# A two-layer token mixer on eight cores: weight loads cut into parts, and gate projections over all steps of the last attention head

### What does this kernel compute?

```python
def stick_breaking_attention(q, k, v):
    ...
        z = jnp.einsum("bqhd,bkhd->bhqk", q[:, q0:kend], k[:, :kend]).astype(jnp.float32) * scale
        ...
        log_beta = jax.nn.log_sigmoid(z)
        log_1m = jnp.where(mask, jax.nn.log_sigmoid(-z), 0.0)
        log_stay = lax.cumsum(log_1m, axis=3, reverse=True) - log_1m
        wts = jnp.where(mask, jnp.exp(log_beta + log_stay), 0.0)
        outs.append(jnp.einsum("bhqk,bkhd->bqhd", wts.astype(v.dtype), v[:, :kend]))
    ...
def even_mixer(h, w_in, pool_w, pool_scale, w_out):
    p = h @ w_in                                                   # (B,S,EVEN_IN)
    q, k, v, u, g = jnp.split(p, np.cumsum([SB_WIDTH, SB_WIDTH, SB_WIDTH, POOL_WIDTH]).tolist(), axis=-1)
    ...
    a = stick_breaking_attention(q.reshape(hs), k.reshape(hs), v.reshape(hs)).reshape(b, s_len, SB_WIDTH)
    po = multiscale_pool(u, pool_w, pool_scale)
    y = jnp.concatenate([a, po], axis=-1) * jax.nn.silu(g)
    return y @ w_out
```

### Which lines change?

The gate weights wg3 are loaded in eight parts, one every fourth step of head 6, where one load stood at its step 8. In head 7 every third step issues a part: four of wu[3], then pw, then four of wu[0] (these behind the values of head 6). The loads of wu[2] and wu[1] also wait for the last transposing DMA, and that of gpost for a pooling projection's end. The gate pieces are spread over all 40 steps of head 7, where its first 8 had none. For this g3s and wu[0] lie elsewhere in the on-chip memory: g3s no longer lies over the v of the head before.

```diff
@@ units_by_step
             if h == 0:
                 tgt = min(n, (cum[hs + 1] + 900 * min(hs + 1, LV) // LV) * n // (cum[-1] + 900))
-            if h == 7:
-                tgt = max(0, cum[hs + 1] - cum[LV]) * n // (cum[-1] - cum[LV])
@@ build
-        g3s = [place("g3s", [128, 512], F32, 65600 + 2048 * j) for j in range(2)]
-
-        wu = {gi: place("wu", [128, 16, 256], BF16, o) for gi, o in ((3, 28736), (0, 57408), (2, 41024), (1, 49216))}
+        g3s = [place("g3s", [128, 512], F32, 57408 + 2048 * j) for j in range(2)]
+
+        wu = {gi: place("wu", [128, 16, 256], BF16, o) for gi, o in ((3, 28736), (0, 61504), (2, 41024), (1, 49216))}
@@ tensor_program
-                        T.wait_ge(wg3_in, 16)
+                        T.wait_ge(wg3_in, 8 * 16)
...
-                    T.wait_ge(wu_in[gi], 16)
+                    T.wait_ge(wu_in[gi], 64 if gi in (3, 0) else 16)
@@ gpsimd_program
-                if hs == LV and h == 6:
-                    behind_fill(("v", 6, 3))
-                    load(wg3[:], w0g[3], wg3_in)
-                if hs == LV and h == 7:
-                    behind_fill(("v", 7, 3))
-                    load(wu[3][:], w0u[3], wu_in[3])
-                    behind_fill(("z", 7 * STEPS_A_HEAD - 1))
-                    load(wu[0][:], w0u[0], wu_in[0])
-                    load(pw[:], pw_d, pw_in)
+                if h == 6 and hs % 4 == 2 and hs < 32:
+                    p = hs // 4
+                    if p == 0:
+                        behind_fill(("v", 6, 3))
+                    load(wg3[:, 2 * p:2 * p + 2, :], w0g[3][:, 2 * p:2 * p + 2, :], wg3_in)
+                if h == 7 and hs % 3 == 2 and hs < 27:
+                    p = hs // 3
+                    if p == 0:
+                        behind_fill(("v", 7, 3))
+                    if p < 4:
+                        load(wu[3][:, 4 * p:4 * p + 4, :], w0u[3][:, 4 * p:4 * p + 4, :], wu_in[3])
+                    elif p == 4:
+                        load(pw[:], pw_d, pw_in)
+                    else:
+                        if p == 5:
+                            G.wait_ge(av_done, 7 * STEPS_A_HEAD)
+                        load(wu[0][:, 4 * p - 20:4 * p - 16, :], w0u[0][:, 4 * p - 20:4 * p - 16, :], wu_in[0])
 
 
             behind_fill(("g3", 3, 0))
+            last = max(TURN)
+            G.wait_ge(at_in[last % 8], TURN[last])
             for gi in (2, 1):
                 load(wu[gi][:], w0u[gi], wu_in[gi])
@@ sync_program
             Q.wait_ge(av_done, N_STEPS)
+            b, f, d = FL["u", 0, 1, 0]
+            Q.wait_ge(full[b], f)
             load(gpost[:], gb_d[1], gpost_in)
```

### What does the profiler show before the change?

One profiled execution on the slowest core, in us unless ns is written; L12 is line 12 of the kernel. 1 busy time (PEld: TensorE's weight loads), 2 busy tenths in 40 slices (PEclk: granted clock), 3 DMA queues, 4 the chain that ended last, 5 costly groups with the idle time before them and its releaser, 6 DMA issues.

```text
span 2194.4 us, 35469 instructions; the slowest of 8 cores (2184.3 to 2194.4 us)
## 1 busy us (share of the span) xinstructions
PE 2136.7 (97%) x12460; PEld 1101.2 (50%) x12460; DVE 969.3 (44%) x1158; ACT 626.5 (29%) x1234; POOL 599.7 (27%) x638
## 2 busy tenths in 40 slices
PE   5999999999988999999999999999999999999998
PEld 3544566666646444444445555544444444444443
DVE  6500277777767567544432222266422222222222
ACT  4511255555544311233331212334000000012221
POOL 0000166666655401133322424400000000003333
PEclk9999999999999999999999999999999999999999
DMA  9531256567655326766653232363421122463444
GB/s 274 124 63 24 21 94 87 91 93 94 94 90 97 57 52 102 158 192 192 192 159 73 53 64 55 62 125 90 93 39 38 36 39 35 77 125 129 153 151 163
DMA packets 202110, 216.61 MB, mean 99 GB/s; under 512 B 162129, under 2 KB 172881, under 8 KB 187985
## 3 DMA queue, kind: packets, MB, share of 16 engines
q1 hardware_dynamic: 180674, 142.52, 25.3%
q0 software_dynamic: 21264, 71.83, 19.9%
HBM read 198.04 MB, written 33.55 MB: 106 GB/s over the span
## 4 chain that ended last, share of the span: by engine, by line
PE 94%; DMA 3%; DVE 1%; issue 0%; ACT 0%; POOL 0%; SPq 0%; DVEq 0%; POOLq 0%; ACTq 0%
PE ps L432 60%; PE ps L696 10%; PE ps L623 10%; PE ps L511 5%; PE ps L642 3%; PE ps L556 3%; PE ps L525 2%; DMA ATt<-At 1%; DVE Cr L974 1%; DMA wg<-w0g 1%; PE ps L583 1%; DMA xq<-x 1%; PE ps L534 1%; PE ps L444 0%; POOL At L1273 0%
## 5 line engine op out<-in xcount | busy, mean ns | idle before, releaser
L432 PE MATMUL ps<-R,w1s 128*128 128x512 bf16 x2048 | 442.2, 379 | 0.0
L1273 POOL TENSOR_TENSOR At<-Cr 128x512 bf16<-128x512 f32 (+3 forms) x320 | 289.0, 912 | 295.2 <-DVE Cr L974 258.5
L432 PE MATMUL ps<-R,wg 128*128 128x512 bf16 x1536 | 338.6, 381 | 0.0
L432 PEld LDWEIGHTS ps<-R,w1s 128*128 128x128 bf16 x2048 | 200.4, 98 | 241.6
L432 PE MATMUL ps<-R,wh 128*128 128x512 bf16 x1024 | 253.4, 381 | 0.1
L432 PEld LDWEIGHTS ps<-R,wg 128*128 128x128 bf16 x1536 | 149.9, 98 | 177.7 <-issue 3.6
L974 DVE TENSOR_TENSOR_SCAN Cr<-ps,Cr,msk 128x512 f32<-128x512 f32 (+2 forms) x192 | 208.0, 1083 | 40.4 <-ACT ps L771 21.7
L432 PE MATMUL ps<-R,w1c 128*128 128x512 bf16 x1024 | 224.5, 379 | 0.1
L771 ACT ACTIVATE ps<-ps 128x512 f32<-128x512 f32 (+3 forms) x320 | 166.0, 522 | 168.9 <-PE ps L525 168.0
L974 DVE TENSOR_TENSOR_SCAN Cr<-ps,msk 128x512 f32<-128x512 f32 (+3 forms) x128 | 142.8, 1118 | 107.1 <-ACT ps L771 91.3
L623 PE MATMUL ps<-R,R 128*128 128x512 bf16 x768 | 168.5, 379 | 0.0
(11 more groups left out here) (132 smaller groups left out, 2032.4 us busy)
## 6 DMA issues: line engine op xcount, KB each, us to landing
xr<-x SPq DMA_DIRECT2D x16, 1024.0 KB, 7.0
x1s<-xr SPq DMA_DIRECT2D x16, 1024.0 KB, 4.9
w1s<-w1s POOLq DMA_DIRECT2D x8, 2048.0 KB, 14.4
xr<-x1s SPq DMA_DIRECT2D x16, 1024.0 KB, 6.7
out<-xr SPq DMA_DIRECT2D x15, 1024.0 KB, 4.7
wh<-w0h POOLq DMA_DIRECT2D x32, 384.0 KB, 5.4
xt<-x SPq DMA_DIRECT2D x8, 1024.0 KB, 14.5
xq<-x SPq DMA_DIRECT2D x8, 1024.0 KB, 16.2
```

The source lines that it names most:

```text
L432: ins = T.matmul(banks[b], lhsT=w[:, dc, c0:c0 + 128], rhs=src[:, dc, tg * 512:(tg + 1) * 512], start=(dc == 0), stop=(dc == 15))
L1273: G.tensor_tensor(out=At[t % 5][:, 0:n], in0=C[:, 512 * c:512 * c + n], in1=C[:, 512 * c + 1:512 * c + 1 + n], op=SUB).then_inc(sub_done, 1)
```

### How long did it take before?

| what | before |
|---|---|
| median of 3 runs | 2193.76 us |
| profiled execution | 2195.45 us, span of its slowest core 2194.4 us |
| spans of the 8 cores | 2184.3 to 2194.4 us |
| TensorE matmul (PE) | 2136.7 us, 97% of the span |
| VectorE / ScalarE / GpSimd | 969.3 / 626.5 / 599.7 us |
| chain that ended last | PE 94%, DMA 3%, VectorE 1% |

### What was predicted before the run?

The prediction took TensorE, busy for 97% of the span, to bound the kernel. Gains of 11, 9 and 7 us sum to 27 us, less 2 us, giving 2168 us, with 2158 to 2184 as range.

### Faster or slower?

Faster: a run takes 0.9% less time than it did.

The changed kernel takes 2173.63 us (median of four; 2172.14 to 2180.86) where the kernel before, run beside it, takes 2195.55. One of the four executions behind 2195.55 fell into a slower state of the chip (2325.22 us) and is left out of what follows: the other three took 2193.15 to 2197.34 us, with 2193.76 as median. That gives a ratio of 0.991 (95% interval 0.9886 to 0.9935), about 20 us less.

What follows compares the result with a forecast made beforehand.

Steps and rivals of the forecast that it cites:

- the three places: Around heads 6 and 7, where TensorE stands still or runs at half clock: head 6, head 7's start, the end; 27 us.
- the sum of 25 us: Whole kernel: gains of 11, 9 and 7 us, 27 us together, less 2 us taken off.
- Head 6: Last gate block's 2 MB load in head 6: in parts it should hold up no turn for long, 11 us saved.
- Head 7: First eight steps of head 7, without projection work: gates in all 40 steps fill them, 9 us saved.
- thinner filling: Head 7: 2 us taken off the sum for this and for turns that pass between the parts.
- The end: Last turns, behind 2 MB of pooling weights: with those loads behind the last turn, 7 us saved.
- The other side: Heads 6 and 7: seventeen parts delay turns, each costs TensorE 2 us, about 2200 us; slower by over 2%: 1%.

### Why the prediction came close, and where it was off

The kernel became faster by about 20 us, to 2173.63 us (ratio 0.991, 95% interval 0.9886 to 0.9935), because TensorE hardly stands still any more around heads 6 and 7. The main cause is that turns of At (DMA transposes that TensorE needs eight steps later) are no longer held up beside whole weight loads. With the gate weights loaded whole again the kernel took 2184.54 us, and head 6 alone went from 59.0 to 66.8 us, the largest single share. The prediction was 2168 us in a range of 2158 to 2184: the three places and the direction were right, the sum of 25 us somewhat high. On the mean of the cores the span fell by 20.9 us.

**Head 6 was the mis-sized term.** The prediction said that the load of the last gate block in parts should hold up no turn for long, and counted 11 us. The mechanism held: a turn beside the whole load took 17.23 us; with spread parts a turn from head 6 to pooling took 3.4 us in the median and 6.3 at most. The size was read from the slowest core of the profiled execution, where head 6 took 71.1 us, 12.0 more than after. Over eight cores it took 65.8 to 71.1, mean 67.4, and after 59.0 on all of them: 8.3 us on the mean. The worst core of one execution is not the typical core.

**Head 7 was nearly right in size and incomplete in reason.** The prediction said that gates in all 40 steps fill the eight empty ones, 9 us less 2 for thinner filling; the measured gain is 5.8 us, 77.2 to 71.4. (Its 9 us set 5.12 us for a gate projection against 3.45; in the same view one at full clock reads 3.62, so this part was worth 1.5 us and not 1.7.) The thinner filling shows: between the start of head 6 and pooling TensorE, on the slowest core, now waits 2.5 us in all for short turns that ScalarE copies, where it waited 0.7 before. But spreading does not bring the gain alone. With the gates spread and the loads of head 7 whole, head 7 took 76.7 us; with the loads in parts and the first eight steps empty it took 77.0; with neither, 77.2. The traces show why. With the gates in 40 steps and the loads whole, TensorE ran out of other work about 12.4 us after the longest turn was issued, on every core; that turn took 15.1 to 17.2 us, and TensorE waited 2.9 to 5.0 us for it. In the kernel before the longest turns of head 7 took 15.3 to 16.95 us, and TensorE waited for none of them on any core. A turn is used eight steps after its own, and a count of steps points the same way, as an estimate that was not tried by itself: eight of 66.7 / 32 = 2.1 us are 16.7 us, eight of 71.4 / 40 = 1.8 us are 14.3, which is still 2 us more than the trace gave. Steps that are filled more evenly need turns that come sooner.

**The end was right.** The prediction counted 7 us from loading the last two pooling groups behind the last turn: 5.0 us came from the last scan to the start of pooling, and 4.5 us at clock 0.50, 2 us lost, now run at 1.00. The kernel before with this wait alone went from 11.7 to 6.9 us at the end, and the last turn took 2.50 us. In the changed kernel the wait is worth more than the change shows: without it the end took 19.2 us and the kernel 2189.33, where the load was issued 0.19 us ahead of the last turn (16.51 us) and no longer 0.24 us behind it (9.25 us).

**The other side did not come.** The fear was that seventeen parts cost 2 us of TensorE each. On the slowest core TensorE's only waits for turns between head 6 and pooling are 2.0 us at the very end, and head 6 at 59.0 us lies 0.6 above head 5 (58.4), which has parts of 384 KB, half as often.

**What gave nothing by itself.** The new places of two buffers in the on-chip memory stood in the runs in which head 6 fell back to 66.8 us and head 7 to 77.0. The later load of gpost did not shorten the end: it took 6.9 us in the kernel before with the wait alone, and 6.9 with the whole change but the first eight steps of head 7 empty.

**Why a load holds up a turn.** In the records of the DMA packets a turn of 128 KB is 512 packets of 256 bytes and, at its end, 32 of 4 bytes. With no load beside it, as the last turn of the changed kernel, its first packet came 1.1 to 1.2 us after its issue and it landed at 2.5, on all cores. Beside a load three things were seen.

First, where both have packets, about one of the turn passes for each packet of the load, counted in stretches of 1 us:

| kernel, stretch | load packets, bytes, mean us | turn packets of 256 bytes |
|---|---|---|
| before, head 6, from 629 us | 15, 16384, 1.26 | 15 |
| before, head 6, from 630 us | 15, 16384, 1.47 | 15 |
| eight parts issued at once, head 6, from 641 us | 83, 2048, 0.18, and 12 of 4 bytes | 96 |
| late pooling loads not behind the last turn, the end, from 760 us | 28, 8192, 0.62 | 28 |

The whole load of gate weights has 128 packets, so few packets of a turn pass beside it: the turn of 17.23 us landed at 641.57 us, the load at 641.58. The Trainium skill, "DMA: Bandwidth & Descriptors", section "Queues, rings and completion order", says that each DMA engine goes round the queue rows that have work, a packet at a time; in these stretches the trace agrees, 15 packets against 15.

Second, a turn issued behind a load sends its first packet late: 4.5 us after its issue beside the eight parts at once, 4.7 beside the whole loads of head 7, 3.6 to 5.0 over the eight cores beside the late pooling loads, and about 3 behind a single part.

Third, the closing packets wait as well. At the end of the kernel before all 512 packets of the last turn had passed 2.1 us after its issue, but its 32 closing ones came 4.9 to 9.2 us after it: there the turn of 9.25 us was not held up by alternation.

A part alone, 128 packets of 2048 bytes, went through in 2.6 us (620.32 to 622.87, and 626.44 to 629.06), which is why spread parts hold up a turn for a few us only. Beside the eight parts at once the turn of 12.38 us waited 4.5 us for its first packet, and then three turns shared what the load left, 1536 packets in 8.3 us.

What stays open: what holds back the first and the closing packets of a turn is not shown. The 2.4 us in the rest of the kernel are only partly shown: in the two kernels with half clock at the start of pooling (before, and the late pooling loads not behind the last turn) the rest takes 1421.8 and 1421.9 us, in the six others 1419.0 to 1420.5, but single cores of one kernel differ by up to 5.7.

### What carries over to other kernels?

Where a small transfer that an engine waits for shares the DMA engines with a weight load, cut the load and issue the parts apart in time; cutting alone gave back 1.1 of 7.7 us here (part of the rest went to issuing eight loads in a row). The slack of such a transfer is the time of the steps between its start and its use, so filling steps more evenly shortens it: fill and cut together; here neither alone moved head 7 by more than 0.5 us. And size a stall over all cores, not on the slowest one of the profiled execution: head 6's stall was 6.8 to 12.0 us over the eight cores of one execution.

### What did the runs show of the hardware?

- Where a load and a turn both had DMA packets to send, they alternated about one to one whatever their sizes: in 1 us 15 packets of 256 bytes beside 15 of 16384, and 28 beside 28 of 8192. A 128 KB turn took 17.23 us beside a 2 MB load and 2.50 us without one.
- A turn was held up at its ends too: issued behind a load of 1 MB or more it sent its first packet 3.6 to 5.0 us after its issue, behind a part of 256 KB about 3 (1.1 to 1.2 without a load), and at the end of the kernel before its last 32 packets, of 4 bytes, came 4.9 to 9.2 us after the issue, though its 512 others had passed at 2.1 us.
- The last turn took 6.9 to 9.5 us over the eight cores when issued 0.24 us ahead of the load at the end, and 14.4 to 16.9 us when issued 0.19 us behind it; in head 6, with other turns in flight, one issued 1.1 us ahead of the load still took 17.23 us.
- After a stall of 15.07 us TensorE was granted 0.50, the lower of its two levels (1.2 of 2.4 GHz), for all of the next 5 us; after waits of about 1 us it stayed at 1.00.
- Eight loads issued in a row held GpSimd for 4.27 us, time in which it did no subtraction.
